# An encoder layer with routed experts: the turned row write of the mix moved to ScalarE, and one set of picks moved ahead of the last selection

## The diff under test

It has two parts. In the mix, ScalarE writes each quarter of the residual less its mean into `h2` in turned order, with four calls right after its square; VectorE then makes two straight passes over the whole row, times `rstd` and the gain, and plus the shift, where it had four turned passes and one straight one. The gain `sc2b` must then itself lie in turned order, so it is turned by four copies, as the shift was before. In the tail, `picks(4)` on VectorE and `pick(4)` on TensorE come ahead of the last selection, and the `warm` calls around them are placed anew. (Two semaphores were also merged into one at the kernel's start, with the same order of work.)

```diff
+            def spread_h2(t):                       # ScalarE
+                if t == 0:
+                    act.wait_ge(S["b_copied"], NP)
+                    act.wait_ge(S["fb_copied"], 2)
+                else:
+                    act.wait_ge(S["h2_stored"], 16 * t)
+                    act.wait_ge(S["h2T_made"], t)
+                for g in range(NQ):
+                    last = nc.scalar.activation(spread(h2, g), quarter(res[t % 2], g), ACT.Identity, bias=mv[:, 0:1])
+                last.then_inc(S["h2_spread"], 1)
...
                 square(t)
+                spread_h2(t)
...
             def gain_first(q):                      # VectorE from here on
...
-                st.done(nv.scalar_tensor_tensor(gain_tmp, sc2b[q], 1.0, ln_b2, ALU.add, ALU.mult))
-                st.done(nv.scalar_tensor_tensor(sc2b[q], sc2b[q], 1.0, ln_g2, ALU.add, ALU.mult))
+                step(nv.scalar_tensor_tensor(gain_tmp, sc2b[q], 1.0, ln_b2, ALU.add, ALU.mult))
+
+            def permuted(dst, src):
+                for g in range(NQ):
+                    st.done(nv.tensor_copy(dst[:, g // 2, g % 2 * DQ:(g % 2 + 1) * DQ].rearrange("p (k j) -> p j k", k=KD), quarter(src, g)))
                 st.sync()
 
             def gain_last(q):
                 step(nv.tensor_tensor(gain_tmp, sh2b[q], gain_tmp, ALU.add))
-                for g in range(NQ):
-                    dst = sh2b[q][:, g // 2, g % 2 * DQ:(g % 2 + 1) * DQ].rearrange("p (k j) -> p j k", k=KD)
-                    st.done(nv.tensor_copy(dst, quarter(gain_tmp, g)))
-                st.sync()
+                permuted(sh2b[q], gain_tmp)
+                step(nv.scalar_tensor_tensor(gain_tmp, sc2b[q], 1.0, ln_g2, ALU.add, ALU.mult))
+                permuted(sc2b[q], gain_tmp)
...
             def h2_out(t, q):
                 dve.wait_ge(S["res_normed"], t + 1)
                 nv.tensor_scalar(mv[:, 1:2], stat[:, 1:2], 1.0 / D, EPS, ALU.mult, ALU.add).then_inc(S["var_ready"], 1)
-                dve.wait_ge(S["shift_ready"], t + 1)
-                if t >= 1:
-                    dve.wait_ge(S["h2_stored"], 16 * t)
-                    dve.wait_ge(S["h2T_made"], t)
-                for g in range(NQ):
-                    st.done(nv.scalar_tensor_tensor(spread(h2, g), quarter(res[t % 2], g), mv[:, 0:1], quarter(sc2b[q], g), ALU.add, ALU.mult))
+                dve.wait_ge(S["h2_spread"], t + 1)
                 dve.wait_ge(S["rstd_ready"], t + 1)
-                st.sync()
-                nv.scalar_tensor_tensor(halves(h2), halves(h2), rstd[:, 0:1], sh2b[q], ALU.mult, ALU.add).then_inc(S["h2_ready"], 1)
+                step(nv.scalar_tensor_tensor(halves(h2), halves(h2), rstd[:, 0:1], sc2b[q], ALU.mult, ALU.mult))
+                nv.tensor_tensor(halves(h2), halves(h2), sh2b[q], ALU.add).then_inc(S["h2_ready"], 1)
...
             places(4)
+            picks(4)
             logits_out(NT - 1)
             select(5)
-            picks(4)
...
             route(NT - 2)                           # TensorE
             g2_part(0, KD)
-            warm(1, 8)
+            warm(1, 1)
             h2_transposes(NT - 1)
-            warm(1, 4)
             rank(4)
             route(NT - 1)
-            warm(1, 16)
+            pick(4)
+            warm(1, 18)
             rank(5)
-            warm(1, 4)
-            pick(4)
+            warm(1, 12)
```

More of the change, by code:

```diff
@@ L387, in encoder @@
         S = {n: sem(n) for n in (
-            "c_loaded rows_loaded small_loaded sp_rows_loaded wsp_loaded ident_made c_silu cT_made c_ready mod_init"
-            " colsT_made cols_ready spw_made spw_ready"
+            "c_loaded rows_loaded small_loaded sp_rows_loaded wsp_loaded ident_made c_silu c_turned c_ready mod_init"
+            " cols_ready spw_made spw_ready"
             " edge_iota spl_ones"
@@ L400, in encoder @@
             " mod2_loaded xr_loaded wout_h_made wout_l_made z2_h_made z2_l_made mix_made res_normed"
-            " res_ready var_ready rstd_ready shift_ready x1_ready x1_stored h2_ready h2_stored h2T_made h2T_copied"
+            " res_ready var_ready rstd_ready shift_ready x1_ready x1_stored h2_spread h2_ready h2_stored h2T_made h2T_copied"
             " logit_made logit_read lT_made lT_copied"
@@ L827, in _ @@
             nc.scalar.activation(c_act[:], c_in[:], ACT.Silu).then_inc(S["c_silu"], 1)
-            act.wait_ge(S["cT_made"], 1)
+            act.wait_ge(S["c_turned"], 1)
             c_ps = ps[4][:, 0:2 * KD].rearrange("p (s k) -> p k s", s=2)
@@ L861, in _ @@
             mod_row_out(0)
-            act.wait_ge(S["colsT_made"], 1)
+            act.wait_ge(S["c_turned"], 2)
             nc.scalar.activation(cols[:], ps[7][:, 0:NCOL], ACT.Copy).then_inc(S["cols_ready"], 1)
@@ L1717, in _ @@
             pe.wait_ge(S["c_silu"], 1)
-            nc.tensor.transpose(ps[4][:, 0:2 * KD], c_act[:], ident[0:2 * KD, 0:2 * KD]).then_inc(S["cT_made"], 1)
+            nc.tensor.transpose(ps[4][:, 0:2 * KD], c_act[:], ident[0:2 * KD, 0:2 * KD]).then_inc(S["c_turned"], 1)
             warm(6, 8)
@@ L1725, in _ @@
             pe.wait_ge(S["rows_loaded"], 48)
-            nc.tensor.transpose(ps[7][:, 0:NCOL], col_rows[:], ident[0:NCOL, 0:NCOL]).then_inc(S["colsT_made"], 1)
+            nc.tensor.transpose(ps[7][:, 0:NCOL], col_rows[:], ident[0:NCOL, 0:NCOL]).then_inc(S["c_turned"], 1)
             transposes(1, 2, xs_b)
```

## The program it belongs to

```
mod = SiLU(c) W_ada + b_ada            # sh1, sc1, g1, sh2, sc2, g2, one row each per sequence
h   = x*(1+sc1) + sh1
mix = token_mixer(h) : [A | B] @ w_out # 1024 x 1024 at the end
x1  = LN(alpha*x + g1*mix) * ln1_g + ln1_b
h2  = x1*(1+sc2) + sh2
top group of 4, then the best 2 of its 8 experts, from h2 @ router weights
y   = sum over the 2 experts of weight * SwiGLU expert(h2)
out = LN(alpha*x1 + g2*y)
```

## The kernel as it stood

| | before |
|---|---|
| time, median of 3 runs | 1137.96 us (1136.25 to 1138.77) |
| the profiled execution | 1136.91 us, span 1135.2 us |
| TensorE matmul busy | 1110.8 us (98%) |
| VectorE busy | 572.5 us (50%) |
| ScalarE busy | 177.6 us (16%) |
| VectorE busy from 390 to 410 us | 18.82 us |
| TensorE busy from 390 to 410 us | 19.61 us |

### One profiled run, no edit

The page is one execution under the profiler, slowest core; times in us unless marked ns, Lnnn a source line. Parts: engine busy times, 40 slices in busy tenths (PEclk is TensorE's granted clock), DMA queues, the critical chain, the costliest instruction groups (busy, mean ns, idle before and its releaser), DMA issues.

```text
span 1135.2 us, 37044 instructions
## 1 busy us (share of the span) xinstructions
PE 1110.8 (98%) x15204; PEld 799.9 (70%) x15205; DVE 572.5 (50%) x1475; ACT 177.6 (16%) x373; POOL 362.2 (32%) x574
## 2 busy tenths in 40 slices
PE   8999999999999999899999999999999999999998
PEld 7889999998878777656666666666666666666643
DVE  3555355457899999743333333333333333333368
ACT  3331111123122222120000000000000000000234
POOL 0043331001000000044444444444444444444323
PEclk9999999999999999899999999999999999999999
DMA  9964231015522356999999867999979999399996
GB/s 308 333 186 150 77 109 42 19 43 162 174 105 112 113 185 236 405 374 412 412 393 413 339 270 311 413 415 412 414 312 415 410 414 415 126 385 413 365 398 265
DMA packets 105347, 319.41 MB, mean 281 GB/s; under 512 B 14475, under 2 KB 46363, under 8 KB 88902
## 3 DMA queue, kind: packets, MB, share of 16 engines
q1 hardware_dynamic: 91366, 288.08, 66.1%
q0 software_dynamic: 12480, 25.23, 6.1%
q10 hardware_dynamic: 1440, 5.24, 1.1%
HBM read 289.63 MB, written 33.61 MB: 285 GB/s over the span
## 4 chain that ended last, share of the span: by engine, by line
PE 79%; DVE 12%; DMA 3%; issue 2%; SPq 2%; ACT 1%; DVEq 0%; POOL 0%; POOLq 0%
PE banks L1968 34%; PE banks L1978 17%; PE banks L1624 4%; PE banks L1625 4%; PE banks L1626 4%; PE banks L1611 2%; PE banks L1613 2%; PE banks L1612 2%; DVE h L1329 2%; PE banks L2034 2%; PE banks L2035 2%; DVE h L1332 1%; DMA ada_raw<-in_w_ada 1%; PE banks L1671 1%; DMA sh2b<-mod_rows 1%
## 5 line engine op out<-in xcount | busy, mean ns | idle before, releaser
L1968 PE MATMUL banks<-gu,xT 128*32 128x256 f32 x7168 | 407.8, 379 | 2.8 <-DVE act_s L1507 1.8
L1968 PEld LDWEIGHTS banks<-gu,xT 128*32 128x32 f32 x7168 | 241.2, 110 | 148.7 <-DVE xT L1503 2.2
L1978 PE MATMUL banks<-dn,aT 128*32 128x256 f32 x3584 | 214.4, 379 | 1.4 <-DVE aT L1511 1.4
L1978 PEld LDWEIGHTS banks<-dn,aT 128*32 128x32 f32 x3584 | 120.6, 110 | 74.3 <-DVE aT L1511 1.8
L1503 DVE STREAM_TRANSPOSE xT<-xg 128x256 f32<-128x256 f32 x113 | 50.4, 446 | 235.4 <-PE banks L1968 235.4
L765 POOL DMA_INDIRECT xg<-h_rows,g_idx x116 | 127.8, 1102 | 120.8 <-POOL g_idx L762 96.5
L777 POOL DMA_INDIRECT y_rows<-y_sb,s_idx x112 | 114.1, 1019 | 112.8 <-POOL s_idx L773 98.8
L1023 ACT ACTIVATE act_s<-banks 128x128 f32<-128x128 f32 x112 | 31.0, 277 | 546.5 <-PE banks L1968 546.5
L1624 PE MATMUL banks<-hT_h,win_h 128*128 128x256 f32 x384 | 110.0, 286 | 2.0 <-ACT z2T L889 1.1
L1625 PE MATMUL banks<-hT_l,win_h 128*128 128x256 f32 x384 | 107.2, 279 | 0.0
L1626 PE MATMUL banks<-hT_h,win_l 128*128 128x256 f32 x384 | 107.2, 279 | 0.0
(11 more groups left out here) (287 smaller groups left out, 1309.6 us busy)
## 6 DMA issues: line engine op xcount, KB each, us to landing
gu<-in_w_gate_up SPq DMA_DIRECT2D x128, 1024.0 KB, 15.3
dn<-in_w_down SPq DMA_DIRECT2D x64, 1024.0 KB, 18.4
y<-y_rows SPq DMA_DIRECT2D x24, 512.0 KB, 12.9
ada_raw<-in_w_ada SPq DMA_DIRECT2D x20, 512.0 KB, 8.2
ada_raw<-in_w_ada SPq DMA_DIRECT2D x10, 1024.0 KB, 5.9
win_raw<-in_w_in SPq DMA_DIRECT2D x8, 768.0 KB, 9.0
h_rows<-h SPq DMA_DIRECT2D x12, 512.0 KB, 2.6
fin<-x_rows SPq DMA_DIRECT2D x12, 512.0 KB
```

The source lines that it names most:

```text
L1968: last = mm(ps[2][g * RB:(g + 1) * RB, 0:2 * HQ], xT[:, k * RB:(k + 1) * RB], cols[:, g], start=k == 0, stop=k == KD - 1)
L1978: last = mm(ps[3][g * RB:(g + 1) * RB, 0:DQ], aT[:, k * RB:(k + 1) * RB], dn[s][:, k, g * DQ:(g + 1) * DQ], start=k == 0, stop=k == KE - 1)
```

## Measured

The kernel now needs 1.3% more time.

The changed kernel takes 1152.85 us, median of 4 runs (1152.57 to 1153.17), against 1138.18 us of the kernel before (median of 4). The ratio is 1.0133, with an interval of 1.0121 to 1.0146: some 15 us slower. The forecast was 1143.2 us and slower; the direction holds, but the time lies outside the range.

What follows compares the result with a forecast made beforehand. The prediction took VectorE's unbroken chain to bound the mix from 288.6 to about 434 us. It summed +6 + 2.2 - 2 - 1 to about +5 us, giving 1143.2 us, range 1136.5 to 1151.

Steps and rivals of the forecast that it cites:

- the direction: Whole kernel: slower by over 0.2% at chance 0.65; 0.16 within 0.2%, 0.19 faster by over 0.2%.
- The step on the chain: Mix, 288.6 to about 434 us: one unbroken chain on VectorE, where added latency counts at once.
- The fixed part of the path: Mix, square to finished h2: 1.28 and 1.22 us plus 0.2 us of handovers, 2.7 us besides ScalarE's quarters.
- ScalarE's four quarters: Mix: VectorE waits them out, 1.3 to 2.6 us, taken as 1.6; about +0.6 us a tile, +6 over ten.
- The slack at the end of the mix: Last two tiles: VectorE waits 1 to 3 us for TensorE, absorbing part of the loss; -2 us in the sum.
- The gains: A second turned set for each sequence, four copies more each time: 2 x 1.1 = +2.2 us.
- The tail: After the mix: VectorE's 1.69 us wait before places(4) shrinks, picks(4) fills the last logits' wait; about -1 us.
- breaks even: Mix, per tile: break-even at 1.0 us for ScalarE's four quarters, 3.7 us before against 2.7 us plus the quarters.

Runs made afterwards that it cites:

- the gains alone: The kernel before with the change's gain sets, its four turned steps on VectorE reading the turned gain: 1143.89 us, ratio 1.0057.
- the mix alone: The changed kernel with the tail of the kernel before, picks(4) after the last selection and the warm matmuls as they were: 1151.53 us, ratio 1.0117.
- the tail alone: The kernel before with only the rearranged tail, picks(4) ahead of the last selection: 1139.22 us over 10 runs, ratio 1.0017.

## Review

### Why the forecast had the side right and the size wrong

**The main cause.** The change makes the kernel 15 us slower (1138.18 to 1152.85 us) because VectorE, on which the mix runs almost without a gap, now stands still in each of 12 tiles until ScalarE has written four turned quarters: 23.9 us of waiting. It sheds four turned steps of together 2.20 us per tile, but takes on that wait of 2.0 us and one more straight pass of 1.22 us, so a tile is about 1.0 us longer. Two runs show it. With two quarters given back to VectorE, the wait is 4.7 us in all, a tile is as long as before within 0.1 us, and the kernel took 1143.31 us, some 9 us less. With the tail as before and all four on VectorE, which then works 1.27 us more per tile, it took 1144.12 us, where the same kernel with ScalarE's quarters took 1151.53.

**The step on the chain was right.** The forecast held that VectorE paces the mix from 288.6 to about 434 us, and that what counts is the path from the square to the finished h2, not VectorE's busy time. The busy time did fall, from 572.5 to 564.4 us, and the kernel is slower. The fixed part of the path, 2.7 us for two straight passes and handovers, holds too: a tile takes 4.73 us with 2.03 us of waiting in it.

**The term that was mis-sized first: ScalarE's four quarters.** The forecast had bounds of 1.3 and 2.6 us from two of ScalarE's passes of 384 elements, and then took 1.6 us, leaning on VectorE's turned copies at 0.28 us. They took 2.28 us, of which VectorE waits out 2.03. A price on VectorE says little about the same pattern on ScalarE: VectorE's four plain turned steps take 1.27 us. With a wait of 2.0 us, a tile costs 1.0 us more, not 0.6, and over all 12 tiles, not ten: 12 us, not 6. Written in straight order, ScalarE's four calls still take 1.69 us, more than the 1.6 us taken for the turned ones, so the larger part is four calls of 256 elements, at a mean of 0.49 us each, and the turned order adds about 0.6 us. The forecast scaled by elements alone; that leaves out what each call costs by itself, an estimated 0.27 us by the line through 0.49 us for 256 elements and 1.15 us for 1024.

**The slack at the end of the mix absorbed little.** The forecast took off 2 us because VectorE would wait for TensorE in the last two tiles. The timeline of the kernel before shows no such wait: from 434 us to the last h2 VectorE stands once, 1.31 us, and for a square:

```profile
441.33 0.15 DVE L1323 TENSOR_SCALAR mv<-stat 128x1 f32<-128x1 f32 x1 [1.31 <-ACT w_mid L960]
```

With the mix changed and the tail as before, the last h2 ended 17.8 us later and TensorE began to transpose it 17.1 us later, so 0.7 us were absorbed, and the last two tiles are longer by the quarters like the others.

**Three single delays were left out, 2.9 us together.** Copies of turned logits now lie behind the quarters in ScalarE's queue, TensorE stands 7.3 us in all for them and in part runs on at 1.2 GHz, and the square of tile 5 is 1.5 us late. With two quarters back on VectorE, TensorE's wait for the copies was 1.8 us and the delay in tile 5 was gone, which supports this chain. That in tile 11 (1.0 us) was still 0.9 us, and one in tile 3 also comes with the gains alone, so the quarters are not shown to cause these two.

**The gains.** A second turned gain set for each sequence was put at 2.2 us. The trace of the kernel before with the new gains gives 1.3 and 1.2 us, and 1.1 more because the first logits come later, TensorE waits 4.6 us for them, and its clock falls. Its turned steps also became slower, by 0.3 to 0.4 us a tile; that is taken out of these figures, but may share in the late logits. The sets were sized well, their consequence was left out.

**The tail was put on the wrong side.** The forecast counted a gain of 1 us from the earlier picks. With the new tail alone the kernel took 0.17% more (interval 0.06 to 0.27%), about 2 us. The wait that the forecast saw, VectorE's before `places(4)`, did shrink from 1.69 to 0.58 us, and with the picks made early the way from the last ranking to the first expert matmul is 13.7 us instead of 16.2. But the last ranking itself comes later: TensorE now stands, in part, between the transposes, the ranking and the picks, its granted clock drops to 0.50 (1.2 GHz), and the 18 filler matmuls ahead of the last ranking take 6.13 us (36 records of 0.17 us), where 16 took 3.82 us before; the last `places` waits 2.17 us for that ranking. The Trainium skill, "TensorE: Matmul & The Clock Gate", section "What's actually happening", says that the lower of the two rates is the default and that activity lifts it; the trace agrees, with a granted clock of 0.50 behind the stretches in which TensorE was busy for 1.1 to 1.8 of 2 us. The kernel before has such a stretch too, only later in its tail (0.54 and 0.50 from 474 to 478 us). From the last h2 to the first expert matmul the traces give 25.6 to 26.9 us with the old tail and 25.9 to 26.5 us with the new one, so in them loss and gain about cancel; where the 2 us of the run's median lie stays open.

**The sum.** In the runs' ratios, the mix alone is 1.17% slower and the tail alone 0.17%, together the 1.33% of the change. Some 9 us go to ScalarE's quarters by the run with two of them given back to VectorE, about 3.6 us to the gains by a trace, and 2 us to the tail.

### What to carry to other kernels

Moving work to an idle engine helps only if the engine that paces the stage has something else to do in the meantime; otherwise the whole length of the moved work, and not its share, stands on the path. Write down the path from the last common event to the result on both sides, with the other engine's full duration in it, and work out at which duration it breaks even (here 1.0 us of waiting, against 2.03 us measured). When the moved length is uncertain by a factor of two, as here, take the price from the receiving engine's own rows at the pattern and the length of call in question, and lean to the dear end.

### What the runs showed of the hardware

- ScalarE pays for short calls and for the turned write: four calls of 128x256 take 1.69 us in straight order and 2.28 us in turned order, where its square, one pass over 1024 elements, takes 1.15 us.
- VectorE writes the same turned pattern, from one straight operand, in 1.27 us for four quarters, about what one straight pass over 1024 elements takes (1.22 to 1.28 us). With a second operand read straight the four take 2.20 us, and with that operand read turned 2.62 us.
- The Trainium skill, "SBUF — State Buffer", section "Door 1: The DMA port swizzle (why `[64,N]` ≈ `[32,N]`)", says that SBUF has lines of 16 bytes and that each access which crosses to a new line pays a penalty. The turned pattern steps by 128 bytes. ScalarE's 0.71 against 0.49 us agrees; VectorE's plain turned writes show no such penalty (1.27 us against 1.22 to 1.28 for a straight pass), while those with a second operand do take longer (2.20 us), so on that engine the measurement decides.
- Filler matmuls are a cost where the clock has fallen: the same 36 records, in part at a granted clock of 0.50, took 4.89 us in one kernel and 6.13 us in another, and the ranking behind them began 1.8 us after its inputs were ready. At a granted clock of 1.00, 32 records took 3.82 us.
